# Expert rows of a two-block transformer kernel: eight U buffers with six filled ahead, and VectorE's rows written out

**Profile.** How to read it: one execution, slowest core, us unless ns; L and a number is a source line. 1 busy time by engine, 2 the same in 40 slices (tenths; PEclk the granted TensorE clock), 3 DMA queues, 4 the chain that set the end, 5 groups by cost and what they waited for, 6 DMA issues and landing times.

```text
span 2565.0 us, 32843 instructions
## 1 busy us (share of the span) xinstructions
PE 2162.8 (84%) x12076; PEld 1625.4 (63%) x12076; DVE 1526.2 (59%) x2139; ACT 693.6 (27%) x1149; POOL 710.7 (28%) x657
## 2 busy tenths in 40 slices
PE   8999999999999999999985687666876669666784
PEld 8999999999999989999942233222332223222331
DVE  5445654555556586756875566555665556555546
ACT  4434544544344344535311011000010001000001
POOL 3000000000001452121264344434444344443443
PEclk9999999999999999999998898888988889888997
DMA  9534454455657545455899999999999999999998
GB/s 274 189 114 150 131 161 133 131 181 165 217 173 237 165 132 167 138 183 186 306 389 422 421 421 422 422 422 421 422 421 421 421 421 394 414 397 422 415 414 334
DMA packets 280849, 754.62 MB, mean 294 GB/s; under 512 B 11985, under 2 KB 213169, under 8 KB 214065
## 3 DMA queue, kind: packets, MB, share of 16 engines
q0 software_dynamic: 74432, 539.07, 51.0%
q1 hardware_dynamic: 206080, 214.23, 26.4%
q10 hardware_dynamic: 240, 0.07, 0.0%
HBM read 751.22 MB, written 2.10 MB: 294 GB/s over the span
## 4 chain that ended last, share of the span: by engine, by line
PE 51%; DMA 33%; DVE 7%; issue 6%; POOL 1%; ACT 1%; ACTq 0%; POOLq 0%; DVEq 0%
PE PS L1705 39%; DMA RAW<-in_peer_u,idxu 32%; PE PS L2021 7%; DVE WL L1063 1%; DVE RAW L1554 1%; DMA EX<-in_peer_v,idxv 1%; PE PS L1848 1%; POOL EX L613 1%; PE PS L1768 1%; PE PS L1826 1%; PE PS L1836 0%; PE PS L1948 0%; POOL RAW L613 0%; DVE RZ L1554 0%; DVE XL L1073 0%
## 5 line engine op out<-in xcount | busy, mean ns | idle before, releaser
L2021 PE MATMUL PS<-EX,RK 128*128 128x512 f32 x1952 | 882.6, 614 | 355.7 <-ACT RK L1030 336.2
L2021 PEld LDWEIGHTS PS<-EX,RK 128*128 128x128 f32 x1952 | 381.4, 197 | 856.1 <-issue 799.5
L1705 PE MATMUL PS<-XH,WH 128*128 128x256 f32 x3024 | 839.8, 286 | 11.4 <-DVE WL L1063 6.7
L1705 PE MATMUL PS<-XH,WL 128*128 128x256 f32 x3024 | 833.3, 284 | 0.0
L1554 DVE CUSTOM_DVE_ANT_0 RAW<-RAW,RZ 128x2048 f32<-128x2048 f32 x240 | 550.3, 2293 | 467.0 <-DMA RAW<-in_peer_u,idxu 464.6
L1705 PE MATMUL PS<-XL,WH 128*128 128x256 f32 x3024 | 761.2, 283 | 5.1 <-DVE XL L1073 3.1
L1063 DVE TENSOR_TENSOR WL<-RAW,WH 128x1024 fp32r<-128x1024 f32 x380 | 479.8, 1275 | 397.0 <-ACT WH L694 394.4
L1705 PEld LDWEIGHTS PS<-XH,WH 128*128 128x128 f32 x3024 | 582.4, 193 | 15.5 <-issue 10.9
L1705 PEld LDWEIGHTS PS<-XH,WL 128*128 128x128 f32 x3024 | 582.6, 193 | 0.0
L694 ACT ACTIVATE WH<-RAW 128x1024 fp32r<-128x1024 f32 x380 | 400.0, 1059 | 568.3 <-PE PS L1705 560.4
L1705 PEld LDWEIGHTS PS<-XL,WH 128*128 128x128 f32 x3024 | 539.4, 192 | 5.9 <-DVE XL L1073 3.5
(11 more groups left out here) (340 smaller groups left out, 1217.9 us busy)
## 6 DMA issues: line engine op xcount, KB each, us to landing
RAW<-in_w_in SPq DMA_DIRECT2D x110, 1024.0 KB, 5.2
RAW<-in_w_out SPq DMA_DIRECT2D x32, 1024.0 KB, 5.4
RAW<-in_w_ple_gate SPq DMA_DIRECT2D x16, 1024.0 KB, 5.6
RAW<-in_peer_wq SPq DMA_DIRECT2D x16, 1024.0 KB, 5.5
RAW<-in_w_up_a SPq DMA_DIRECT2D x8, 1024.0 KB, 5.6
RAW<-in_w_up_b SPq DMA_DIRECT2D x8, 1024.0 KB
EX<-in_peer_v,idxv POOLq DMA_INDIRECT x252, 18.0
RAW<-in_peer_u,idxu POOLq DMA_INDIRECT x240
```

The source lines that it names most:

```text
L1705: ins = mm(o[:, t, :], w[:, q, k, c], x[:, n, :], start=(begins and k == t == m == 0), stop=(ends and k == QUARTER_KT - 1 and m == len(pai ...
L2021: ins = mm(bank(4 * (1 - hf) + c), left, right[:, 512 * c:512 * (c + 1)], start=False, stop=True, skip_group_check=True)
```

**Old kernel.**

| what | value |
|---|---|
| time, median of 3 runs | 2567.93 us (2566.24 to 2570.18) |
| the profiled execution: time / span | 2567.97 us / 2565.0 us |
| busy: PE / DVE / ACT / POOL | 84% / 59% / 27% / 28% of the span |
| gathers (queue q0) | 539.07 MB, 51.0% of 16 engines' span |
| chain that ended last | PE 51%, DMA 33%, DVE 7%, issue 6% |
| largest lines of that chain | PE L1705 39%, U gathers 32%, PE L2021 7% |

**Computes.**

```python
def peer_ffn(z, peer_wq, keys1, keys2, peer_u, peer_v):
    ...
    def chunk(zc):                                   # 128 tokens
        q = (zc @ peer_wq).reshape(PEER_CHUNK, PEER_HEADS, 2, PEER_HALF)
        s1 = jnp.einsum('chd,hkd->chk', q[:, :, 0], k1)
        s2 = jnp.einsum('chd,hkd->chk', q[:, :, 1], k2)
        v1, i1 = lax.top_k(s1, PEER_TOPK)
        v2, i2 = lax.top_k(s2, PEER_TOPK)
        ...
        top_s, top_pos = lax.top_k(cand, PEER_TOPK)  # 16 of 16 x 16 sums
        expert = jnp.take_along_axis(cand_idx, top_pos, axis=-1)
        gate = jax.nn.softmax(top_s, axis=-1)
        u = jnp.take(peer_u, expert, axis=0)
        act = jax.nn.gelu(jnp.einsum('chkd,cd->chk', u, zc))
        v = jnp.take(peer_v, expert, axis=0)
        w = gate * act
        return jnp.einsum('chk,chkd->cd', w, v)
```

**Modification.** The U buffers become eight: the four in `RAW`, two over the space of `h2T`, and `qlow` and `qhigh`. The U gather for pick k waits for the dot of pick k - 6 in place of k - 4. The first six of row 1 also wait until TensorE has read `h2T`. The four V gathers of the last row that go into U buffers wait for dots 8 to 11 of that row in place of dots 12 to 15. VectorE's rows 2 to 14 are written out one after the other in place of two loops of two rows each. The rest of the diff makes semaphores free: several with one use become counts on a shared one (`vec_t`, `gl_t`, `hid_turned` and `pt_t` become `small_t`; `xrt_ready` and `fin_rt` join `rtn_ready`; `fin_sq` joins `ssn_ready`).

```diff
+U_SLOTS, U_AHEAD = 8, 6
...
-        u_landed = [ctx.enter_context(nc.semaphore(f"u_landed{s}")) for s in range(4)]
+        u_landed = [ctx.enter_context(nc.semaphore(f"u_landed{s}")) for s in range(U_SLOTS)]
...
-        ubuf = [view(RAW, (s + 2) % 4 * D, D) for s in range(4)]
+        ubuf = [view(RAW, (s + 2) % 4 * D, D) for s in range(4)] + [view(RZ, D * n, D) for n in range(2)] + [qlow, qhigh]
...
-                return ubuf[k - 8], u_landed[k - 8], ROWS * 64 + 16
+                return ubuf[k - 8], u_landed[k - 8], ROWS * 32 + 16
...
                 if reused:
-                    g.wait_ge(S["u_used"], r * TOPK + (k - 3))
-                gather(peer_u, ubuf[k % 4], u_landed[k % 4], idxu, par, k)
+                    g.wait_ge(S["u_used"], r * TOPK + (k + 1 - U_AHEAD))
+                gather(peer_u, ubuf[k % U_SLOTS], u_landed[k % U_SLOTS], idxu, par, k)
...
             for k in range(V_SLOTS):
                 gather_v(0, 0, k, reused=False)
-            for k in range(4):
+            g.wait_ge(S["h2t_done"], 2)
+            for k in range(U_AHEAD):
                 gather_u(1, 1, k, reused=False)
...
-                    if k < 12:
-                        gather_u(r + 1, 1 - par, 4 + k)
+                    if k < TOPK - U_AHEAD:
+                        gather_u(r + 1, 1 - par, U_AHEAD + k)
                     else:
-                        gather_u(r + 2, par, k - 12)
+                        gather_u(r + 2, par, k + U_AHEAD - TOPK)
...
             for k in range(8, TOPK):
                 if k < 12:
-                    g.wait_ge(S["u_used"], ROWS * TOPK + (k - 11))
+                    g.wait_ge(S["u_used"], (ROWS - 1) * TOPK + (k + 1))
...
-            with v.Fori(1, PEER_HEADS // 2) as i:
-                for par in range(2):
-                    expert_row(0, i * 2 + par, par)
-            with v.Fori(PEER_HEADS // 2, PEER_HEADS - 1) as i:
-                for par in range(2):
-                    expert_row(1, i * 2 + par, par)
-            expert_row(1, ROWS - 2, 0)
+            for r in range(2, ROWS - 1):
+                expert_row(r // PEER_HEADS, r, r % 2)
             expert_row(1, ROWS - 1, 1, last=True)
```

More of the change, by code:

```diff
@@ L121 @@
     "ident_ready", "ones_ready", "dist_ready", "half_ready", "zero_ready", "pad_zeroed", "wt_ready",
-    "vec_t", "vecs_ready", "xss_ready", "xrt_ready", "xn_ready", "xt_done",
+    "small_t", "vecs_ready", "xss_ready", "xn_ready", "xt_done",
     "xh_ready", "x_ready", "sum_ready", "ss_done", "rt_ready",
-    "kv_evac", "gl_ready", "gl_t", "gates_ready", "vt_done", "vall_ready", "dup_done", "kpad_a", "kpad_v",
-    "kab_ready", "hid_done", "hid_tanh", "hid_turned", "hid_ready", "kc_done", "kc_ready", "kcdup_done", "kcpad_ready",
+    "kv_evac", "gl_ready", "gates_ready", "vt_done", "vall_ready", "dup_done", "kpad_a", "kpad_v",
+    "kab_ready", "hid_done", "hid_tanh", "hid_ready", "kc_done", "kc_ready", "kcdup_done", "kcpad_ready",
     "mean_done", "xc_ready", "vsq_ready", "var_done", "vrt_ready", "y_ready", "yt_done", "vn_ready", "sv_done",
-    "sgu_t", "sgu_t_evac", "ob_ready", "pt_t", "pt_ready", "xt2_done", "xt2_ready",
+    "sgu_t", "sgu_t_evac", "ob_ready", "pt_ready", "xt2_done", "xt2_ready",
     "ss2_ready", "rs1_ready", "res_ready", "gx_ready", "pooled", "pool_mm", "pool_y", "xc2_ready", "lam_u", "lam_ready",
@@ L130 @@
     "keys_t", "keys_evac", "h2t_done", "ssn_ready", "rtn_ready", "znat_ready", "sc_done",
-    "sc_evac", "fin_y", "fin_sq", "fin_sum", "fin_rt", "fin_rs", "fin_out", "fin_left",
+    "sc_evac", "fin_y", "fin_sum", "fin_rs", "fin_out", "fin_left",
 )
@@ L634, in _ @@
                     g.wait_ge(S["sc_done"], 4)
-                gather(peer_u, early_ubuf(k), u_landed[k % 4], idxu, 0, k)
+                gather(peer_u, early_ubuf(k), u_landed[k % U_SLOTS], idxu, 0, k)
             g.wait_ge(S["w_used"], QUARTERS * PANELS)
@@ L664, in _ @@
                     gather_v(ROWS - 1, 1, k - 8)
-                if k < 12:
-                    gather_u(ROWS - 1, 1, 4 + k)
+                if k < TOPK - U_AHEAD:
+                    gather_u(ROWS - 1, 1, U_AHEAD + k)
             for k in range(8, TOPK):
                 if k < 12:
-                    g.wait_ge(S["u_used"], ROWS * TOPK + (k - 11))
+                    g.wait_ge(S["u_used"], (ROWS - 1) * TOPK + (k + 1))
                 elif k - 12 in LAST_DVE:
@@ L726, in _ @@
             line.do(a.activation(xsq[0], xnat0[:, 0, :], ACT.Square, accum_out=ssn[:, 0:1]))
-            a.activation(rtn[:, 0:1], ssn[:, 0:1], ACT.Sqrt, scale=1.0 / D, bias=eps[:, 0:1]).then_inc(S["xrt_ready"], 1)
+            a.activation(rtn[:, 0:1], ssn[:, 0:1], ACT.Sqrt, scale=1.0 / D, bias=eps[:, 0:1]).then_inc(S["rtn_ready"], 1)
             a.wait_ge(S["x_in1"], 16)
@@ L730, in _ @@
             a.wait_ge(S["xss_ready"], 2)
-            a.activation(rtn[:, 1:2], ssn[:, 1:2], ACT.Sqrt, scale=1.0 / D, bias=eps[:, 0:1]).then_inc(S["xrt_ready"], 1)
+            a.activation(rtn[:, 1:2], ssn[:, 1:2], ACT.Sqrt, scale=1.0 / D, bias=eps[:, 0:1]).then_inc(S["rtn_ready"], 1)
             a.wait_ge(S["vecs_ready"], 1)
@@ L877, in _ @@
             last_panel("out", 1, 3, x1)
-            a.wait_ge(S["pt_t"], 1)
+            a.wait_ge(S["small_t"], 4)
             a.activation(pT, tiles2(4), ACT.Copy).then_inc(S["pt_ready"], 1)
@@ L1014, in first_half_norm @@
                 a.wait_ge(S["v_used"], PEER_HEADS * TOPK)
-                a.activation(stage[:, 0, :], bank(4, 4), ACT.Square, accum_out=ssn[:, 0:1]).then_inc(S["fin_sq"], 1)
-                a.wait_ge(S["fin_sq"], 1)
-                a.activation(rtn[:, 0:1], ssn[:, 0:1], ACT.Sqrt, scale=1.0 / D, bias=eps[:, 0:1]).then_inc(S["fin_rt"], 1)
+                a.activation(stage[:, 0, :], bank(4, 4), ACT.Square, accum_out=ssn[:, 0:1]).then_inc(S["ssn_ready"], 1)
+                a.wait_ge(S["ssn_ready"], 3)
+                a.activation(rtn[:, 0:1], ssn[:, 0:1], ACT.Sqrt, scale=1.0 / D, bias=eps[:, 0:1]).then_inc(S["rtn_ready"], 1)
             def weight_row(r, par, first=False, last=False):
@@ L1044, in _ @@
                 a.wait_ge(S["fin_y"], c + 1)
-                a.activation(squares_out[:, at], whole[:, at], ACT.Square, accum_out=ssq[:, c:c + 1]).then_inc(S["fin_sq"], 1)
+                a.activation(squares_out[:, at], whole[:, at], ACT.Square, accum_out=ssq[:, c:c + 1]).then_inc(S["ssn_ready"], 1)
             a.wait_ge(S["fin_sum"], 1)
-            a.activation(rtn[:, 1:2], ssn[:, 1:2], ACT.Sqrt, scale=1.0 / D, bias=eps[:, 0:1]).then_inc(S["fin_rt"], 1)
+            a.activation(rtn[:, 1:2], ssn[:, 1:2], ACT.Sqrt, scale=1.0 / D, bias=eps[:, 0:1]).then_inc(S["rtn_ready"], 1)
             a.wait_ge(S["fin_rs"], 1)
@@ L1089, in done @@
                 v.wait_ge(S["w_used"], quarters_before(section, j + 1, i))
-            v.wait_ge(S["xrt_ready"], 1)
+            v.wait_ge(S["rtn_ready"], 1)
             do(v.reciprocal(rsn[:, 0:1], rtn[:, 0:1]))
@@ L1100, in _ @@
             v.tensor_tensor(ssn[:, 1:2], sums[:, 0:1], sums[:, 1:2], ALU.add).then_inc(S["xss_ready"], 1)
-            v.wait_ge(S["xrt_ready"], 2)
+            v.wait_ge(S["rtn_ready"], 2)
             do(v.reciprocal(rsn[:, 1:2], rtn[:, 1:2]))
@@ L1105, in _ @@
                 v.tensor_scalar(x, x, rsn[:, 1:2], None, ALU.mult).then_inc(S["xn_ready"], 1)
-            v.wait_ge(S["vec_t"], 1)
+            v.wait_ge(S["small_t"], 1)
             v.tensor_copy(vecs[:], bank(0)[:, 0:VEC_COLS]).then_inc(S["vecs_ready"], 1)
@@ L1121, in _ @@
                 if j == 1:
-                    v.wait_ge(S["gl_t"], 1)
+                    v.wait_ge(S["small_t"], 2)
                     for seg, (branch, tile) in enumerate(((1, 1), (2, 1), (1, 0), (2, 0), (0, 0), (0, 1))):
@@ L1133, in _ @@
                 if j == 4:
-                    v.wait_ge(S["hid_turned"], 1)
+                    v.wait_ge(S["small_t"], 3)
                     turned = bank(6)[:, 0:2 * (SPANS + 1)].rearrange("p (s t n) -> p s t n", s=2, t=2)[:, :, :, 0:NC_BLOCKS]
@@ L1479, in token_norm @@
             def token_norm(hf):
-                v.wait_ge(S["rtn_ready"], hf + 1)
+                v.wait_ge(S["rtn_ready"], 2 + hf + 1)
                 do(v.reciprocal(rsn[:, hf:hf + 1], rtn[:, hf:hf + 1]))
@@ L1552, in dot @@
             def dot(hf, r, par, k, buf):
-                v.wait_ge(u_landed[k % 4], r * 64 + 16 * (k // 4 + 1))
+                v.wait_ge(u_landed[k % U_SLOTS], r * 32 + 16 * (k // U_SLOTS + 1))
                 v.tensor_tensor_reduce(out=buf, in0=buf, in1=znat[:, hf, :], scale=1.0, scalar=0.0,
@@ L1625, in expert_row @@
                         v.wait_ge(S["idx_ready"], r * 2 + 3)
-                    dot(hf, r, par, k, ubuf[k % 4])
+                    dot(hf, r, par, k, ubuf[k % U_SLOTS])
                 weights(r, par)
@@ L1643, in _ @@
                 if n == 4:
-                    v.wait_ge(S["fin_rt"], 1)
+                    v.wait_ge(S["rtn_ready"], 5)
                     do(v.reciprocal(rsn[:, 0:1], rtn[:, 0:1]))
```

(12 more changed lines are left out.)

**Forecast.** The prediction took transfers to bound the expert rows, with time to win only where they fall below 422 GB/s. Its sum was 2568 - 9 (dips) - 2 (tail) = 2557 us, written-out rows counting 0, range 2548 to 2568 us.

**After the run.** About level: a run takes 0.22% less time than it did.

| | before | after |
|---|---|---|
| time, median | 2568.97 us (17 runs, 2564.20 to 2570.87) | 2563.57 us (17 runs, 2559.21 to 2564.56) |
| ratio after / before | | 0.9978 (95% interval 0.9971 to 0.9985) |
| profiled execution: time / span | 2567.97 / 2565.0 us | 2561.90 / 2559.2 us |
| start of the last dot | 2521.56 us | 2510.58 us |
| from there to the end of the span | 43.4 us | 48.6 us |

The kernel became faster by 0.22%, which is 5.6 us (the two medians lie 5.4 us apart); 11 us were forecast. The dots end 11.0 us earlier, and what follows them takes 5.2 us longer. The last gather ends 5.9 us earlier, and the span 5.8 us. An instruction packet is a transfer that brings an engine a piece of its own code; those of queue q14 have 8 KB each in this stage.

A forecast was written before the change was run, and what follows sets the result against it.

The forecast's parts named there:

- The transfers bound the expert rows: Expert rows, from slice 20 on: 421 to 422 GB/s; VectorE waits 435.9 us for U, so faster VectorE alone gains nothing.
- The dips below 422 GB/s, late and at row turns, are lost time, of which the depth gives back 9 us: Late row turns: V gather waits hold back U gathers; six ahead give 5 us of cover, winning 9 of 11.5 us.
- 2.5 of 11.5 us: Six slices at 394 to 414 GB/s: deficit 11.5 us, only 9 counted, since engines lagging in a dip keep working.
- In the tail 2 us are won: Last row: V gathers 8 to 11 start four dots earlier; 2 us counted of 3.2 us lost from 2540 us.
- Written-out rows count 0: VectorE rows: writing them out removes loop turns lying under waits and adds code to fetch; counted as 0 us.
- The strongest way to the other side is VectorE's longer code, with a stall in each row: 13 rows: late code fetches stall 2.4 us each, 31 us against 11 gained, 2588 us; slower by over 0.2%: chance 0.09.

**Why the prediction was wrong.**

The main cause: the written-out VectorE rows made the kernel faster, by 5.6 us with the whole change (ratio 0.9978, 0.9971 to 0.9985), because they need fewer instruction packets (8 KB transfers of VectorE's own code, on queue q14) in the stage in which the gathers saturate the transfers: 15 against 20 from 1400 to 2500 us, at about 1.1 us each. With the written-out rows alone the kernel took 2564.30 us, a ratio of 0.9988 (0.9979 to 0.9997): 3.1 us, with the rest of the 5.6 us inside the noise. The two additional U gathers in flight (eight U buffers with six filled ahead in place of four) won nothing that could be measured by themselves: with the depth alone the kernel took 2567.96 us, a ratio of 1.0 (0.9991 to 1.0009). The prediction had 9 of its 11 us from that depth and none from the written-out rows. That the time fell, and fell inside the range of 2548 to 2568 us, is therefore luck.

- **"The transfers bound the expert rows."** Right, though the page moves 421 to 422 GB/s only from slice 22 on and not from slice 20 (306 GB/s), which no term rests on. VectorE waited for U 435.9 us before and 446.3 us after. But the bound is not the sum of the 16 transfer engines; it is the slowest of them. At the end of the changed kernel one engine's worth of transfers alone goes on for 8 us at 27 GB/s, about 1/16 of the full 422 GB/s, while TensorE waits 8.3 us for the last V gather.
- **"The dips below 422 GB/s, late and at row turns, are lost time, of which the depth gives back 9 us."** This is the step that failed. The dips were filled, as forecast: the slices of 394 to 415 GB/s became 421 to 422. But they were not what the time hung on. With the written-out rows alone the dips stayed, at 388 to 390 GB/s, and the time was 2564.30 us; with the depth alone they were filled, and the time was that of before. The reading that fits both is that in a dip the other engines are idle because they are ahead, while the slow one is still at work. The prediction had noted that lagging engines keep working in a dip and took off 2.5 of 11.5 us for it; it should have asked whether the last engine was ever idle.
- **"In the tail 2 us are won."** Not seen. The last dot (VectorE's last product with a gathered U buffer) starts 11.0 us earlier (2510.58 against 2521.56 us), and the stretch from there to the end grew from 43.4 to 48.6 us. About 5 us of both are order alone, since with six ahead the last U gather stands two gathers, 2 x 2.5 us, earlier in the queue. What counts is the end of the last gather: it came 5.9 us earlier with the whole change (2544.97 against 2550.83 us), but not with the depth alone (2552.53 us). TensorE's wait for the last V gather rose from 2.3 to 8.3 us, as the lag of the slowest engine, which the shallow queue had shown as dips, now shows at the end.
- **"Written-out rows count 0."** Mis-sized; the runs show no other gain. The second VectorE loop (rows 8 to 13) fetched its code again and again, ten 8 KB packets from 1960 to 2290 us against three in the changed kernel. After such a packet the next U landing came 0.95 us late, 5.92 us after the one before it in place of 4.97 us. With 128 semaphore increments per row added to VectorE's code, 13 more packets made the span 14.0 us longer, 2573.2 against 2559.2 us, while VectorE's waits for U stayed at 449 us. It is not the loop's own stalls: at a turn VectorE waited up to 5.5 us for its next instruction, but the dots after it made that up, all but 0.97 us for each packet.
- **"The strongest way to the other side is VectorE's longer code, with a stall in each row."** It named the right thing with the wrong place and sign. Such stalls did not come: VectorE's waits for its own next instruction, from 1400 us on, fell from 14.4 us to 0.3 us. Code does cost time here, but through the transfers, and for rows 8 to 13 the loop needed more of it than straight code. For rows 2 to 7 it was the other way in packets, none from 1550 to 1870 us with the loop and three with straight code; with that loop put back and the rest written out, the kernel took 2560.30 us (0.9958 to 0.9982 of before). That this beats the whole change (0.9971 to 0.9985) is likely but not shown.

The Trainium skill, in "Runtime: NRT & Kernel Launch", section "Instruction fetch mechanics", says that a taken branch whose target lies outside the loaded window makes the engine fetch that page before it can go on, and names this as one reason why kernels prefer unrolled code. The second loop agrees, with its ten packets against three and its waits of up to 5.5 us; the first loop, of equal length, fetched none between 1550 and 1870 us. The same section calls the cost of crossing into a new block mostly hidden. For the written-out VectorE rows that holds, with 0.3 us of waits for instructions; for the kernel the measurement decides, at about 1.1 us for each packet.

What is not shown: that all the 8 KB instruction packets that delay the gathers go over one and the same transfer engine. The records do not name it; it is inferred from the single engine left over at the end and from the lasting delay after such a packet. Why the gather packet beside each instruction packet takes 0.66 to 0.97 us, and why the second loop fetches and the first does not, was not tried.

**What to carry to other kernels.**

Where gathers spread over all transfer engines saturate them, ask whether the last engine is ever idle before counting a dip in GB/s as lost time; a share of 1/16 at the end of the stage shows a straggler, and a deeper queue here only moved its lag to the end. Count the instruction packets in such a stage, per loop and per straight stretch, and look for those after which every later landing is late. The kernel with the lowest time here kept the loop that fetched nothing and wrote out the one that did. Of a change in two parts, price each part by itself, the "free" part too.

**What the runs showed of the hardware.**

An instruction packet of 8 KB took 0.31 to 0.34 us in most cases, and one gather packet beside it took 0.66 to 0.97 us in place of 0.31 us. Where the packet moved the dots it put them back by 0.95 us, and in the time it cost about 1.1 us: 14.0 us of span for 13 packets more, 5.6 us for 5 fewer with the whole change (3.1 us, within a wide interval, with the written-out rows alone). Two loops of the same VectorE code, three turns of two rows each, behaved differently: one fetched nothing between 1550 and 1870 us, the other about five packets per turn. VectorE's stall of 5.5 us at a turn of the second loop cost nothing by itself, as the dots behind it stood up to 1.9 us closer until the landings bound them again.
